# Decoder trunk with a mixture of experts on one core: input and first weights taken in smaller pieces, part of a convolution on another engine, and attention scores in another order

## The edit

Six things are changed.

1. The input is normalized tile by tile: squares, mean, root, reciprocal and scaling of tile 0, then of tile 1. xT0 and xT1 now hold tile 0 and xT2 and xT3 tile 1. ACT loads its Sqrt table ahead of the input.
2. The first weights, q, come in two loads with a semaphore each. ACT casts the first piece right behind xT0. In the first high pass PE waits for each token tile by itself.
3. The fill par moves from behind vc to behind q. The DVE steps on lambda move from behind the convolution into the kva stage, and ACT's Exp for them moves ahead of the kva copies.
4. POOL computes the convolution of channel tiles 0 and 1, into u, with rr as scratch; DVE keeps tiles 2 and 3. PE waits for both before r0. `splits(12)` moves behind kc_mean, and on ACT the root of kc_mean moves behind the gate Tanhs.
5. The compressed scores are computed for two heads at once: cmpT is laid out with zeros outside the diagonal blocks, and 8 matmuls of 128 rows and 32 columns take the place of 16 with 64 rows and 15 columns, in one fill Sc instead of two.
6. In a unit, the scores of the next unit stand between the transposes and the weighted sums.

```diff
-FILLS = ([f"xT{i}" for i in range(4)] + ["q0", "q1", "kva0", "kva1", "kvb0", "kvb1", "kc", "vc", "par", "rx0", "rx1",
+FILLS = ([f"xT{i}" for i in range(4)] + ["q0", "q1", "par", "kva0", "kva1", "kvb0", "kvb1", "kc", "vc", "rx0", "rx1",
-         "sc0", "sc1", "Sc0", "Sc1", "sh0", "sh1"] + fills_of_unit(0) + ["ga0_0", "ga0_1"] + fills_of_unit(1)
+         "sc0", "sc1", "Sc", "sh0", "sh1"] + fills_of_unit(0) + ["ga0_0", "ga0_1"] + fills_of_unit(1)
...
-        cmpT = part(a_att, 8832, (GROUPS, 16))
+        cmpT = part(a_att, 9312, (GROUPS, 2, 16))
...
+        q_half, u_low = sem("q_half"), sem("u_low")
...
-                    columns(name, C_Q, CB)
+
+                    for hf in range(2):
+                        sp.dma_start(dst[:, hf * KH:(hf + 1) * KH], win_v[:, hf * KH:(hf + 1) * KH, C_Q:C_Q + CB]
+                                     ).then_inc((q_half, slot_full[0])[hf], 16)
...
+            g.memset(cmpT[:], 0.0).then_inc(pads, 1)
+            pool.wait_ge(bank_free[FI["par"] % 4], FI["par"] // 4 + 1)
+            pool.wait_ge(bank_free[FI["rx0"] % 4], FI["rx0"] // 4 + 1)
+            for k in range(RNN_TAPS):
+                for ct in range(2):
+                    src = rxp[:, ct, k:k + S]
+                    r = ROWS["cw"] + k * CT + ct
+                    wk = pcol[:, r:r + 1]
+                    if k == 0:
+                        step(g.tensor_scalar(u[:, ct, :], src, wk, pcol[:, ROWS["cb"] + ct:ROWS["cb"] + ct + 1],
+                                             ALU.mult, ALU.add))
+                    else:
+                        step(g.tensor_scalar(rr[:, ct, :], src, wk, None, ALU.mult))
+                settle()
+                for ct in range(2 if k else 0):
+                    ins = g.tensor_tensor(u[:, ct, :], u[:, ct, :], rr[:, ct, :], ALU.add)
+                    if k == RNN_TAPS - 1 and ct == 1:
+                        ins.then_inc(u_low, 1)
+                    else:
+                        step(ins)
+                if k < RNN_TAPS - 1:
+                    settle()
...
-                    if PIECES[n][1] == 0:
+                    if n == 0:
+                        act.wait_ge(q_half, 16)
+                    elif n == 1 or PIECES[n][1] == 0:
...
+            act.wait_ge(ident_ready, 1)
+            a.activation(small[:, 92:93], ident[:, 0:1], ACT.Sqrt)
-            act.wait_ge(x_mean, 1)
-            a.activation(small[:, 4:6], small[:, 2:4], ACT.Sqrt).then_inc(x_root, 1)
-            for i in range(4):
+                act.wait_ge(x_mean, t + 1)
+                a.activation(small[:, 4 + t:5 + t], small[:, 2 + t:3 + t], ACT.Sqrt).then_inc(x_root, 1)
+            def x_high(i):
+                t, hf = i // 2, i % 2
-                a.copy(xh[:, 4 * (i // 2):4 * (i // 2) + 4, (i % 2) * P:(i % 2 + 1) * P],
-                       bank3(f"xT{i}", 4, P)).then_inc(xh_ready, 1)
+                a.copy(xh[:, 4 * hf:4 * hf + 4, t * P:(t + 1) * P], bank3(f"xT{i}", 4, P)).then_inc(xh_ready, 1)
+            x_high(0)
+            splits(1)
+            x_high(1)
+            x_high(2)
+            x_high(3)
+            act.wait_ge(lam_ready, 1)
+            a.activation(small[:, 24:28], small[:, 20:24], ACT.Exp).then_inc(lam_exp, 1)
...
-            act.wait_ge(lam_ready, 1)
-            a.activation(small[:, 24:28], small[:, 20:24], ACT.Exp).then_inc(lam_exp, 1)
...
-            act.wait_ge(kc_mean, 1)
...
+            act.wait_ge(kc_mean, 1)
+            a.activation(small[0:NCMP, 70:72], small[0:NCMP, 68:70], ACT.Sqrt).then_inc(kc_root, 1)
...
-            dve.wait_ge(x_squares, 2)
-            signal(v.tensor_scalar(small[:, 2:4], small[:, 0:2], 1.0 / D, EPS, ALU.mult, ALU.add), x_mean, 1)
-            settle()
-            dve.wait_ge(x_root, 1)
-            chain(v.reciprocal(small[:, 6:8], small[:, 4:6]))
+                dve.wait_ge(x_squares, t + 1)
+                signal(v.tensor_scalar(small[:, 2 + t:3 + t], small[:, t:t + 1], 1.0 / D, EPS, ALU.mult, ALU.add),
+                       x_mean, t + 1)
+                dve.wait_ge(x_root, t + 1)
+                chain(v.reciprocal(small[:, 6 + t:7 + t], small[:, 4 + t:5 + t]))
+                t, hf = i // 2, i % 2
-                c = slice(4 * (i // 2), 4 * (i // 2) + 4), slice((i % 2) * P, (i % 2 + 1) * P)
-                free(v.tensor_tensor(xl[:, c[0], c[1]], bank3(f"xT{i}", 4, P), xh[:, c[0], c[1]].bitcast(fp32),
+                free(v.tensor_tensor(xl[:, 4 * hf:4 * hf + 4, t * P:(t + 1) * P], bank3(f"xT{i}", 4, P), xh[:, 4 * hf:4 * hf + 4, t * P:(t + 1) * P].bitcast(fp32),
...
+            full(dve, "par")
+            free(v.tensor_copy(pcol[:], bank("par")[:, 0:NROWS]), "par")
+            settle()
+            lam = pcol[:, ROWS["lam"]:ROWS["lam"] + CT]
+            chain(v.tensor_scalar(small[:, 16:20], lam, -1.0, None, ALU.mult))
+            signal(v.tensor_tensor(small[:, 20:24], small[:, 16:20], lam, ALU.min), lam_ready, 1)
+            do(v.tensor_scalar(small[:, 40:44], pcol[:, ROWS["ba"]:ROWS["ba"] + CT], 0.5, None, ALU.mult))
+            do(v.tensor_scalar(small[:, 44:48], pcol[:, ROWS["bx"]:ROWS["bx"] + CT], 0.5, None, ALU.mult))
+            do(v.tensor_scalar(small[:, 60:61], col("qn"), HD ** -0.5, None, ALU.mult))
+            dve.wait_ge(lam_exp, 1)
+            z, w, w2_, acc = (small[:, c:c + CT] for c in (24, 28, 32, 36))
+            chain(v.tensor_scalar(w, z, 2.0, None, ALU.add))
+            chain(v.reciprocal(w, w))
+            chain(v.tensor_tensor(w, w, z, ALU.mult))
...
+            chain(v.tensor_scalar(acc, w2_, 1.0 / 17, None, ALU.mult))
+            for k in (15, 13, 11, 9, 7, 5, 3):
+                chain(v.scalar_tensor_tensor(acc, acc, 1.0 / k, w2_, ALU.add, ALU.mult))
+            chain(v.scalar_tensor_tensor(acc, acc, 1.0, w, ALU.add, ALU.mult))
...
+            chain(v.scalar_tensor_tensor(small[:, 48:52], acc, -4.0, small[:, 16:20], ALU.mult, ALU.add))
+            signal(v.tensor_scalar(small[:, 52:56], small[:, 48:52], 2.0, None, ALU.mult), lru_scale, 1)
...
-            full(dve, "par")
-            free(v.tensor_copy(pcol[:], bank("par")[:, 0:NROWS]), "par")
...
-                for ct in range(CT):
+                for ct in range(2, CT):
...
-            dve.wait_ge(lam_exp, 1)
-            z, w, w2_, acc = (small[:, c:c + CT] for c in (24, 28, 32, 36))
...
-            signal(v.tensor_scalar(small[:, 52:56], small[:, 48:52], 2.0, None, ALU.mult), lru_scale, 1)
...
-            splits(12)
-            dve.wait_ge(pads, 3)
+            dve.wait_ge(pads, 4)
...
+            splits(12)
...
-            free(v.tensor_scalar(cmpT[:, :, 0:NCMP], bank("kcT")[:, 0:32].rearrange("p (g n) -> p g n", g=2)[:, :, 0:NCMP],
-                                 col("kn", 0), None, ALU.mult), "kcT")
+            for j in range(2):
+                r = slice(j * HD, (j + 1) * HD)
+                ins = v.tensor_scalar(cmpT[r, :, j, 0:NCMP],
+                                      bank("kcT")[r, 0:32].rearrange("p (g n) -> p g n", g=2)[:, :, 0:NCMP],
+                                      col("kn", 0, r), None, ALU.mult)
+                if j == 0:
+                    do(ins)
+                else:
+                    free(ins, "kcT")
...
-            for a in range(2):
-                name = f"Sc{a}"
-                full(dve, name)
-                scp = bank(name)[:, 0:TT * HEADS * 8].rearrange("p (t h n) -> p t h n", t=TT, h=HEADS // 2)
...
+            full(dve, "Sc")
+            scp = bank("Sc")[:, 0:TT * HEADS * 16].rearrange("p (t h n) -> p t h n", t=TT, h=HEADS)
+            for t in range(TT):
+                ins = v.tensor_tensor(pc[:, t, :, 0:NCMP], scp[:, t, :, 0:NCMP],
+                                      bc(nmask[:, t, :].unsqueeze(1), [P, HEADS, NCMP]), ALU.add)
...
-                    if turned:
-                        wait_freed(f"{turned}{2 * hf}")
-                        wait_freed(f"{turned}{2 * hf + 1}")
+                            if turned and not low:
+                                wait_freed(f"{turned}{2 * i + hf}")
...
-            def turn_tokens(names, ready):
-
...
+            for i in range(4):
+                t, hf = i // 2, i % 2
+                pe.wait_ge(x_normed, t + 1)
+                for k in range(4):
+                    ins = t_.transpose(bank(f"xT{i}")[:, k * P:(k + 1) * P],
+                                       tok[:, t, (4 * hf + k) * P:(4 * hf + k + 1) * P], ident[:, :])
+                close(ins, f"xT{i}")
...
-            turn_tokens([(i, f"xT{i}") for i in range(4)], lambda i: pe.wait_ge(x_normed, i % 2 + 1))
+            pe.wait_ge(rows_loaded, 16 * N_ROWDMA)
+            open_("par")
+            close(t_.transpose(bank("par")[:, 0:P], prow[:, :], ident[:, :]), "par")
...
-            pe.wait_ge(consts, 1)
-            pe.wait_ge(rows_loaded, 16 * N_ROWDMA)
...
+            pe.wait_ge(u_low, 1)
...
-            for a in range(2):
-                open_(f"Sc{a}")
-                for tt in range(TT):
```

(87 more changed lines are left out.)

2 lines of the change are left out of this document (added).

## What the kernel has to compute

```
xn = RMSNorm(x)
[rnn_x | rnn_y | q | k_cmp | v_cmp | k_sel | v_sel | k_win | v_win | nsa_gates | sc_B | sc_C | sc_h | merge_gates] = xn @ W_in
y_rnn = gelu(rnn_y) * RG_LRU(conv4(rnn_x))
y_nsa = g_cmp*Att_cmp + g_sel*Att_sel + g_win*Att_win     (8 heads of 64, 2 key/value groups)
y_sc  = sc_B * conv3(sc_C * sc_h)
x = x + W_o( sum_b sigmoid(merge_gate_b) * (y_b @ P_b) )
x = x + HierMoE(RMSNorm(x))      (4 groups of 8 experts, top 1 group, top 2 experts in it)
RG_LRU: r, i = sigmoid(block-diagonal products of u); a = exp(-8 * r * softplus(-lambda)); a linear scan over the tokens
```

## Where the time went without the edit

| what | value |
| --- | --- |
| median of 3 runs | 515.76 us (513.81 to 516.61) |
| the profiled execution, its time | 515.35 us |
| its span, first to last instruction | 513.2 us |
| PE, DVE, ACT, POOL busy | 427.8, 217.6, 173.7, 23.2 us |
| mean DMA rate over the span | 286 GB/s |

### One profiled run, no edit

One profiled execution on the slowest core, in us unless ns is written; L12 is line 12 of the kernel. 1 busy time (PEld: TensorE's weight loads), 2 busy tenths in 40 slices (PEclk: granted clock), 3 DMA queues, 4 the chain that ended last, 5 costly groups with the idle time before them and its releaser, 6 DMA issues.

```text
span 513.2 us, 6709 instructions
## 1 busy us (share of the span) xinstructions
PE 427.8 (83%) x2765; PEld 304.2 (59%) x2765; DVE 217.6 (42%) x338; ACT 173.7 (34%) x265; POOL 23.2 (5%) x51
## 2 busy tenths in 40 slices
PE   0799995999999999999999899895693939578396
PEld 0689894999877788788878845433241323324122
DVE  2554999256769977394384622101010010101011
ACT  3537625864447444443445412111110101111001
POOL 8500000000000000000003100000000000000000
PEclk9899999898999999999999799989696989879699
DMA  8938583143423317399648899999999999999882
GB/s 304 308 148 279 199 316 127 51 165 132 150 68 144 106 61 283 136 394 397 220 165 328 329 372 427 423 421 424 420 428 421 425 420 428 421 427 420 337 326 84
DMA packets 38375, 146.74 MB, mean 286 GB/s; under 512 B 2539, under 2 KB 3680, under 8 KB 27088
## 3 DMA queue, kind: packets, MB, share of 16 engines
q1 hardware_dynamic: 36752, 143.24, 71.2%
q10 hardware_dynamic: 848, 2.62, 1.4%
q0 software_dynamic: 752, 0.55, 0.5%
HBM read 145.35 MB, written 1.05 MB: 285 GB/s over the span
## 4 chain that ended last, share of the span: by engine, by line
PE 53%; DMA 29%; DVE 11%; issue 3%; ACT 2%; SPq 2%; DVEq 0%
DMA ring<-in_exp_w_down 27%; PE psum L1397 16%; PE psum L1785 8%; PE psum L1393 8%; PE psum L1598 6%; PE psum L1633 4%; DVE wl L875 3%; SPq L385 2%; PE psum L1570 2%; PE psum L1727 1%; PE psum L1681 1%; DMA tok<-in_x 1%; DVE a_rnn L981 1%; PE psum L1499 1%; PE psum L1552 1%
## 5 line engine op out<-in xcount | busy, mean ns | idle before, releaser
L875 DVE TENSOR_TENSOR wl<-ring,wh 128x2048 fp32r<-128x2048 f32 (+1 forms) x38 | 84.8, 2237 | 46.6 <-ACT wh L575 43.9
L575 ACT CAST wh<-ring 128x2048 fp32r<-128x2048 f32 (+1 forms) x38 | 70.9, 1868 | 59.3 <-PE psum L1397 23.8
L1785 PE MATMUL psum<-ring,a_moe 128*32 128x512 f32 x256 | 41.1, 799 | 50.6 <-DMA ring<-in_exp_w_down 50.2
L1397 PE MATMUL psum<-wh,xh 128*128 128x512 f32 (+1 forms) x144 | 55.4, 388 | 2.7 <-ACT wh L575 2.7
L1785 PEld LDWEIGHTS psum<-ring,a_moe 128*32 128x32 f32 x256 | 10.5, 141 | 75.5 <-issue 73.4
L1397 PE MATMUL psum<-wh,xl 128*128 128x512 f32 (+1 forms) x144 | 55.0, 385 | 0.0
L1742 PE MATMUL psum<-ring,yT 128*32 128x512 f32 x112 | 49.4, 594 | 0.0
L1393 PE MATMUL psum<-xh,wh 128*128 128x256 f32 x160 | 42.6, 302 | 2.2 <-ACT a_rnn L645 2.2
L1336 DVE COPY yT<-psum 128x512 f32<-128x512 f32 x8 | 5.5, 691 | 87.0 <-PE psum L1785 87.0
L1393 PE MATMUL psum<-xl,wh 128*128 128x256 f32 x160 | 41.8, 297 | 0.0
L1328 DVE COPY a_moe<-psum 128x256 f32<-128x256 f32 x8 | 3.4, 424 | 80.0 <-PE psum L1764 80.0
(11 more groups left out here) (300 smaller groups left out, 685.2 us busy)
## 6 DMA issues: line engine op xcount, KB each, us to landing
ring<-in_exp_w_down SPq DMA_DIRECT2D x32, 1024.0 KB, 16.9
ring<-in_w_in SPq DMA_DIRECT2D x13, 2048.0 KB, 7.5
odd<-in_exp_w_gate SPq DMA_DIRECT2D x12, 1024.0 KB, 19.9
odd<-in_exp_w_up SPq DMA_DIRECT2D x12, 1024.0 KB, 21.9
a_att<-in_exp_w_gate SPq DMA_DIRECT2D x8, 1024.0 KB, 16.3
a_att<-in_exp_w_up SPq DMA_DIRECT2D x8, 1024.0 KB, 19.0
ring<-in_exp_w_gate SPq DMA_DIRECT2D x8, 1024.0 KB, 15.3
ring<-in_exp_w_up SPq DMA_DIRECT2D x8, 1024.0 KB, 17.4
```

Of the source, the lines that this page charges most:

```text
L575: a.copy(high, src).then_inc(hi_ready, 1)
L875: signal(v.tensor_tensor(low, src, halves(m, wh)[1].bitcast(fp32), ALU.subtract), lo_ready, m + 1)
L1397: ins = t_.matmul(bank(name)[:, 0:n], xp[:, kk, i * P:(i + 1) * P], wv[:, k, :], start=start, stop=stop)
L1785: ins = t_.matmul(xo[e * SLOTS:(e + 1) * SLOTS, hf, :], hT[:, c, e * SLOTS:(e + 1) * SLOTS], wd[e // E2][:, e % E2, c, hf * CB:(hf + 1) * ...
```

## On the chip

Run time went down by 3.7%.

Four runs of the changed kernel took 496.27 us in the median (495.0 to 496.87), four of the kernel before on the same chip 515.53 (513.81 to 516.61). The ratio is 0.9626, 95% interval 0.9593 to 0.9659: 3.7% faster. The forecast was 499.0, and the time lies in its range of 494 to 508.

What follows compares the result with a forecast made beforehand. PE was taken to bound over half the run, then the experts' down-weight loads. Terms 5.5 - 2.3 + 7.1 + 3.0 + 2.8 gave 16.1 us off the profiled 515.35, so 499 us, range 494 to 508.

Steps and rivals of the forecast that it cites:

- start: Input and first q matmuls, up to kva: 6.0 us less by the order of steps, taken as 5.5, between 3.8 and 6.0.
- kva to the turns of q and k: Stage up to PE's wait at L1471: 0.4 gained, 2.0 lost to POOL holding DVE, 0.7 to a slow stretch; 2.3 lost.
- gate fills: Waits before i1 (3.0) and sb (2.2) go, less 0.3 for ACT being late with sc1.
- slow stretch in sb: Stretch at 1.2 GHz in sb goes with both waits: 11.7 instead of 13.9, 2.2 us gained.
- compressed scores: 16 passes remain of 32, at 0.106 us each: 1.7 us gained, nought if a pass costs double.
- slow stretch in sh: sh, behind the compressed scores, expected at sc's 11.7 instead of 13.0: 1.3 us gained.
- units 0 to 2: Next scores fill the waits for copies: 1.9 us saved in units 0 and 2, 0.9 in unit 1; 2.8 gained.
- experts: From 285 us on, bound by loads that start from PE events: an earlier trunk moves this part as a whole.
- the hold: Five DVE instructions before PE's wait may each wait for POOL: 0 to 6.5 us, taken as 2.0 lost.
- Rival (a): POOL and DVE don't hold each other; third stage gains 0.4 instead of losing 2.3: 496.5 us, chance 0.22.
- a sign of being wrong: POOL instructions above 1.3 us, listed among the things that would show the forecast wrong.
- rival (b): POOL late, PE waits at r0: 1.29 an instruction, 7 us, and the slow stretch returns, 2.2: 508 us, chance 0.12.

Runs made afterwards that it cites:

- start_old: Changed kernel with parts 1 and 2 undone (input in one go, q in one load, old casts and waits): 502.25 us, ratio 0.9716.
- conv_dve_tt: conv_dve plus six unneeded POOL additions with two SBUF inputs (128x256): 497.45 us in one run.
- after_again: The changed kernel run once more, unchanged, on the chip of three of the undoing runs: 496.21 us, ratio 0.9599.
- conv_dve: Changed kernel with the whole convolution on DVE again and none on POOL: 495.39 us, ratio 0.9599.
- best_pool: Changed kernel, half the convolution still on POOL; on DVE lambda's chain one piece earlier, low piece 8 behind the turns of q and k: 492.82 us, ratio 0.9543.
- b_reorder: Kernel before with only low pieces 10 and 11 behind kc_mean on DVE and kc_mean's root behind ACT's gate Tanhs: 508.35 us, ratio 0.9855.
- order_old: Changed kernel with only the order undone: low pieces 10 and 11 ahead of cmp2, kc_mean's root ahead of the gate Tanhs: 501.98 us, ratio 0.9728.
- sc_old: Changed kernel with part 5 undone, compressed scores as 16 matmuls of 64 rows and 15 columns in two fills: 499.02 us, ratio 0.9642.
- units_old: Changed kernel with part 6 undone, the next unit's scores behind the weighted sums again: 498.86 us, ratio 0.9647.
- lam_late: Changed kernel with lambda's 16 DVE steps and ACT's Exp for them back in their old places: 494.84 us, ratio 0.9594.

## Afterwards

### Why the prediction was right

By its own terms, from the profiled executions (a start here is that of a block in the chain, except in the first line, which compares the ends of one matmul in the two timelines):

| step | predicted | measured |
| --- | --- | --- |
| start, end of the first kva matmul 31.72 to 25.61 | 5.5 | 6.1 |
| kva to the turns of q and k | -2.3 | +0.1 |
| gate fills, up to the start of sb | 4.9 | 5.5 |
| slow stretch in sb | 2.2 | 2.4 |
| compressed scores | 1.7 | 1.7 |
| slow stretch in sh | 1.3 | 1.4 |
| units 0 to 2 | 2.8 | 3.1 |
| experts | 0 | 0 |
| sum | 16.1 | 20.3 |

(4.9 is 3.0 + 2.2 - 0.3. The first four measured: 31.33 + 0.39 - 25.14 - 0.47 = 6.1; PE's L1471 at 65.10 became L1510 at 58.92, 6.2 in all, so 0.1 more; sb 89.87 - 78.21 = 11.7, so 5.5 more; its duration 13.89 - 11.50.)

**The start** came as worked out: first q matmul forecast at 13.5 and at 13.11, low pass at 18.0 and at 17.71, kva at 25.3 and at 25.14. I had taken 0.5 off for a slow stretch that did not come. start_old confirms 6.0 by the medians. The Trainium skill, "TensorE: Matmul & The Clock Gate", Part 4, says that transposes don't count as busy for the clock, and the estimate by it was 3.2. The row at 13.44 disagrees with it, and so do start_old's first two, 0.47 and 0.46 where a matmul at 1.2 GHz takes 0.63.

**The term that was wrong** is the one for the hold: "Five waits cost between 0 (they don't meet) and 6.5; I take 2.0", and the 0.7 for a slow stretch behind the longer stall. POOL does hold DVE, as forecast, but the size was wrong. DVE's two lines grew by 0.24 instead of 2.0, no stretch followed, and the chain ahead of them gave 0.3 for the 0.4 forecast (L953 at 62.48 became L1007 at 56.05, 6.4 earlier against the 6.1 of kva): +0.1 in all instead of -2.3. The runs show why the step could not be sized as I did: the hold depends on the kind of POOL's instruction, +0.4 for one input and +1.7 for two on the same DVE line, and in the change POOL's instructions beside these lines (L565, L568) were one-input ones. Had POOL's adds met these lines, conv_dve_tt says that it would have been nearer to 2.0. The stretch that I gave half a chance was meant for a stall of 3.6; conv_dve_tt has that stall and the stretch, which cost 1.3. In the change the stall was 2.1, and at that length one execution in eleven has it, after_again, for 1.6. So the price of 1.3 was about right, and the term fell with the stall. Of the 4.2 us between the sum and the measurement this term is 2.5. Rival (a), without a hold, had 496.5, and the time is its time, but its ground, that the engines don't hold each other, is refuted by conv_dve_tt. No errors cancelled in the sum: every other term came out at or above its forecast.

The Trainium skill, "SBUF — State Buffer", section "SBUF: two separate sides", says that one engine blocks while the other has the shared port pair. The rows agree so far that instructions of both engines grow when they meet. Who pays depends on the place: beside DVE's long subtractions it is POOL (5.95 against 1.79 us a pair), beside the short steps of the convolution it is DVE. There its two scalings took 1.02 instead of 0.69 and its six steps 3.84 instead of 2.54 (halves of conv_dve's 1.38 and 5.09), 1.6 us in all, while POOL's pair at 67.31 took 1.99, 0.2 more than in a quiet place (1.79 in best_pool). It cost nothing, since DVE had 4.07 us of idleness behind it.

**POOL's instructions** cost more than the 0.7 I took: by pairs, 0.71 to 0.87 for an add, 1.0 to 1.7 for a product with its wait for DVE. That is above the 1.3 that I had named as a sign of being wrong, but only the total decides. 14 of them took 16.3 us, inside the bound of 9.8 + 8.7 = 18.5 from the sum's own terms. The start was earlier than I reckoned, so POOL ended at 71.13, and u was wanted at 74.56: the margin was 3.4, and PE would have begun to wait only if the work had taken 1.21 times as long ((74.56 - 54.82) / 16.3). The 7 us of rival (b) needed 1.6 times.

**The gate fills** gave 5.5 for a forecast of 5.2 less 0.3; ACT was in time for sc's second fill. But the text credits DVE's lighter load first ("DVE halves 16 convolution steps and loses lambda's chain and two 2.29 subtractions"). The order mattered: b_reorder moves these two subtractions and ACT's root alone, starts sb 5.4 us earlier and has it at 11.50. order_old has all the rest, and from the turned q to sb it takes 23.87 us, where before took 24.77 and the change 19.29: 0.9 of the 5.5. The sum was right for a reason of which two parts in three did little.

**Compressed scores.** A pass of 128 rows and 32 columns takes 0.106 (1.70 / 16), the same as one of 64 rows and 15 columns, as forecast. That sh then loses its slow stretch was an expectation without a row; sc_old makes it a fact, since undoing only this brings 13.21 back.

**Units.** 0.9, 1.0 and 1.15, by PE's starts; forecast 2.8, measured 3.1. units_old gives 2.65 by the medians.

**The rest.** By medians on one chip, undoing the start costs 6.0, the scores 2.8, the units 2.65; on another, undoing the order costs 6.6 against conv_dve and 7.1 against lam_late (the change itself did not run there). With 6.6 these add to 18.1 of the 19.3 and 21.3 us that the change gained over before in its two comparisons; the half convolution and the early lambda give 0 and -0.4. The remaining 1 to 3 us I did not trace; parts undone one by one need not add up, and the spread of the medians is part of it.

### What to carry to other kernels

When two waits of the engine that bounds the kernel end at an engine's queue, look first at what is queued ahead of the releasing instruction and is not needed yet: here three moved lines gave 7.7 us, and taking half of a computation to another engine gave nothing. Price a helper on POOL by what runs on DVE in just those microseconds and by its number of SBUF inputs, not by a lone row, and count what DVE loses: its half of the convolution took three quarters of the time of the whole. And where stages of equal work take unequal time, read the granted clock: the stretches at 1.2 GHz in sb and sh gave 3.8 of the 20.3 us here and the one in the start about 1.5, and they went by removing stalls of 2 to 3 us and a run of tiny passes.

### What was not expected of the hardware

- Between POOL and DVE, each pays in its place. A pair of 128x256 products on POOL took 1.79 to 2.07 us without a long DVE instruction beside it, 3.41 beside one DVE subtraction (2.45) and 5.95 beside two. On four 128x256 additions DVE lost 0.2 to 0.4 us to one-input instructions of POOL and 1.7 to two-input ones, and 1.3 on six steps of the convolution beside both kinds. Its one-input instructions were held too: 0.61 for 0.18 (L1079), 1.02 for 0.69 (L1034).
- Behind a run of 32 passes of 15 columns a stretch at 1.2 GHz came with PE busy throughout (sc_old, 0.50 from 105.5 to 108.5), in all three profiled kernels that have it; in eleven executions with 16 passes of 32 columns it did not.
- Two executions of one program differ by 1.8 us, and 1.6 of it is whether such a stretch follows the same stall of 2.1 us.
